# Gate matmuls of a recurrent block as three passes on rounded high and low parts

**Trace summary.** How to read it: one execution, slowest core, us unless ns; L and a number is a source line. 1 busy time by engine, 2 the same in 40 slices (tenths; PEclk the granted TensorE clock), 3 DMA queues, 4 the chain that set the end, 5 groups by cost and what they waited for, 6 DMA issues and landing times.

```text
span 2642.2 us, 39672 instructions
## 1 busy us (share of the span) xinstructions
PE 2567.1 (97%) x14786; PEld 2507.0 (95%) x14786; DVE 1637.4 (62%) x3085; ACT 678.9 (26%) x1043; POOL 651.7 (25%) x379
## 2 busy tenths in 40 slices
PE   8999999999999999999999999799999999999998
PEld 6999999999999999999998888699999999999998
DVE  5788778568557567576588999736343343343344
ACT  5333224131101101001035666503010010010113
POOL 1221221322222222222222222132322232223221
PEclk8999999999999999999999999899999999999999
DMA  7422222312222222222223111211111111111111
GB/s 260 147 75 72 72 76 74 124 41 86 59 80 76 63 75 71 64 82 61 67 84 112 40 40 39 72 58 41 40 47 41 40 40 47 40 40 40 42 45 71
DMA packets 260067, 181.23 MB, mean 69 GB/s; under 512 B 9109, under 2 KB 253589, under 8 KB 259094
## 3 DMA queue, kind: packets, MB, share of 16 engines
q1 hardware_dynamic: 258852, 169.99, 21.1%
q10 hardware_dynamic: 1138, 10.21, 1.0%
HBM read 165.48 MB, written 14.69 MB: 68 GB/s over the span
## 4 chain that ended last, share of the span: by engine, by line
PE 82%; DVE 12%; issue 4%; ACT 2%; DMA 0%; SPq 0%; DVEq 0%; POOL 0%; ACTq 0%; POOLq 0%
PE psum L627 77%; DVE mod_sum L1392 2%; PE psum L943 2%; DVE gated_f L1832 1%; PE mod_psum L654 1%; DVE h_lo L1425 1%; DVE x L1449 1%; DVE sumsq L1363 1%; DVE sumsq L1434 1%; DVE h_lo L1418 1%; DVE mod_sum L1387 0%; DVE s_bwd L1672 0%; DVE v_raw L1715 0%; PE psum L823 0%; DVE gated_b L1832 0%
## 5 line engine op out<-in xcount | busy, mean ns | idle before, releaser
L627 PE MATMUL psum<-h_hi,w_hi 128*128 128x384 f32 (+1 forms) x2880 | 673.6, 342 | 18.8 <-DVE gate_raw L1444 9.5
L582 POOL CAST w_hi<-w_raw 128x1024 fp32r<-128x1024 f32 x184 | 199.0, 1082 | 1906.6 <-PE psum L627 1087.1
L627 PE MATMUL psum<-h_hi,w_lo 128*128 128x384 f32 (+1 forms) x2880 | 659.4, 337 | 0.0
L627 PE MATMUL psum<-h_lo,w_hi 128*128 128x384 f32 (+1 forms) x2880 | 659.3, 337 | 0.0
L627 PEld LDWEIGHTS psum<-h_hi,w_hi 128*128 128x128 f32 x2880 | 514.9, 189 | 32.2 <-issue 10.5
L1449 DVE SCALAR_TENSOR_TENSOR x<-psum,mod,x 128x768 f32<-128x768 f32 (+2 forms) x432 | 238.7, 611 | 472.3 <-PE psum L627 472.3
L627 PEld LDWEIGHTS psum<-h_lo,w_hi 128*128 128x128 f32 x2880 | 518.4, 189 | 0.0
L627 PEld LDWEIGHTS psum<-h_hi,w_lo 128*128 128x128 f32 x2880 | 517.7, 189 | 0.0
L584 POOL TENSOR_TENSOR w_lo<-w_raw,w_hi 128x1024 fp32r<-128x1024 f32 x184 | 444.1, 2413 | 14.8
L1080 ACT ACTIVATE relu<-relu,bias 128x384 f32<-128x384 f32 x128 | 72.0, 610 | 1207.5 <-DVE relu L1504 1207.5
L627 PE MATMUL psum<-hid_hi,w_hi 128*128 128x384 f32 x1536 | 352.0, 337 | 2.8 <-DVE x L1449 2.8
(11 more groups left out here) (242 smaller groups left out, 1756.2 us busy)
## 6 DMA issues: line engine op xcount, KB each, us to landing
w_raw<-in_mlp_w SPq DMA_DIRECT2D x128, 512.0 KB, 4.1
mod_raw<-in_mod_w SPq DMA_DIRECT2D x160, 256.0 KB, 2.9
w_raw<-in_ab_w_in SPq DMA_DIRECT2D x24, 512.0 KB, 4.2
x_spill<-x ACTq DMA_DIRECT2D x2, 4608.0 KB, 13.1
w_raw<-in_lru_w_in SPq DMA_DIRECT2D x16, 512.0 KB, 4.2
x<-x_spill SPq DMA_DIRECT2D x2, 2880.0 KB, 9.4
x_rows<-in_x_sample SPq DMA_DIRECT2D x8, 512.0 KB, 6.9
scale_raw<-in_mod_w SPq DMA_DIRECT2D x2, 2048.0 KB, 15.4
```

The source lines that it names most:

```text
L582: pool.tensor_copy(w_hi[:, s, :], w_raw[:, s, :]).then_inc(hi_done, 1)
L627: mm = pe.matmul(psum[:, s, c, 0:end - c * CH], w, v[:, k, c * CH:end], start=(first and n == 0 and w is hi[k] and v is in_hi), stop=(last ...
```

**Timings so far.**

- median of three executions: 2644.48 us (2639.7 to 2644.95)
- profiled execution: its time / span in the trace: 2644.28 us / 2642.2 us
- TensorE matmul, weight load busy: 2567.1 us (97%), 2507.0 us (95%)
- VectorE, ScalarE, GpSimd busy: 1637.4 us (62%), 678.9 us (26%), 651.7 us (25%)
- gates on TensorE (L943): 192 records, first start 1429.8 us, last 1675.9 us
- 1490 to 1520 us, of 30: TensorE / VectorE / ScalarE / GpSimd busy: 29.05 / 26.75 / 19.19 / 4.10 us

**Reference program.**

```python
def block_diag_linear(x, w, bias):
    b, l, _ = x.shape
    y = jnp.einsum('blnc,ncd->blnd', x.reshape(b, l, LRU_BLOCKS, LRU_BS), w)
    return y.reshape(b, l, D_RNN) + bias

def rg_lru_dir(xc, wa, ba, wx, bx, lam, h0):
    r = jax.nn.sigmoid(block_diag_linear(xc, wa, ba))
    ig = jax.nn.sigmoid(block_diag_linear(xc, wx, bx))
    log_a = -LRU_C * r * jax.nn.softplus(-lam)
    a = jnp.exp(log_a)
    mult = jnp.sqrt(-jnp.expm1(2.0 * log_a))
    return linear_scan(a, mult * (ig * xc), h0)

# layer 1
gate_in, x_in = jnp.split(h @ lru_w_in[o].astype(f32), 2, axis=-1)
xc = centred_dwconv(x_in, lru_conv_w[o].astype(f32), lru_conv_b[o].astype(f32))
h_f, s_f = rg_lru_dir(xc, ...)                 # forward
h_b, s_b = rg_lru_dir(jnp.flip(xc, 1), ...)    # backward
mix = (jax.nn.gelu(gate_in) * (h_f + jnp.flip(h_b, 1))) @ lru_w_out[o].astype(f32)
```

**Change tried.** Each gate's weights `gate_w` are split by GpSimd into `gate_hi` and `gate_lo`, and `xc` by ScalarE into `xc_hi` and by VectorE into `xc_lo`. Each gate is then three passes over the three banks, as in the projections. The parts of the next block's `xc` are made in the middle of a block: the high part behind ScalarE's exponentials, the low part ahead of VectorE's output gate; those of the first block are made right behind its convolution. The weights of a block are loaded once those of the block before are split, where they waited for its gates.

```diff
@@ -215,6 +215,10 @@
         CTX0 = LPAD + LAT + RPAD
         xin = sb("xin", [CTX0 + LPAD + CTX + RPAD], tables_at)
         gate_w = sb("gate_w", [4, P], tables_at + 4 * 1160)
+        gate_hi = sb("gate_hi", [4, P], None, F32R)
+        gate_lo = sb("gate_lo", [4, P], None, F32R)
+        xc_hi = tile_at(9, "xc_hi", F32R)
+        xc_lo = sb("xc_lo", [TOK], mod_raw_at, F32R)
 
         par_rows = sb("par_rows", [2, P], t_at[0])
         ws_rows = sb("ws_rows", [HEADS, P], t_at[1])
@@ -328,6 +332,10 @@
         y_rstd_ready = sem("y_rstd_ready")
         q_dec_ready = sem("q_dec_ready")
         xc_ready = sem("xc_ready")
+        xc_part_hi = sem("xc_part_hi")
+        xc_split = sem("xc_split")
+        gate_part_hi = sem("gate_part_hi")
+        gate_split = sem("gate_split")
         gate_landed = sem("gate_landed")
         heads_passed = sem("heads_passed")
         out_passed = sem("out_passed")
@@ -533,7 +541,7 @@
 
             def load_gates(b):
 
-                sp.wait_ge(mini_done, at(b, BLK_MINIS, AT_MIX[1].minis))
+                sp.wait_ge(gate_split, at(b, 1, 1))
                 for d in range(2):
                     for j, name in enumerate(("lru_gate_a_w", "lru_gate_x_w")):
                         src = a[name][0, d, ds(b, 1)].rearrange("a c d -> (a c) d")
@@ -568,6 +576,7 @@
         @block.gpsimd
         def _(pool):
             pool.nop().then_inc(split_done, 2)
+            pool.nop().then_inc(gate_split, 1)
             pool.memset(ones[:], 1.0).then_inc(ones_set, 1)
             pool.memset(eps[:], EPS).then_inc(ones_set, 1)
             pool.memset(one[:], 1.0).then_inc(ones_set, 1)
@@ -599,7 +608,30 @@
             for n in range(EARLY_DVE, EARLY):
                 early_low(n)
             split(outs, 1)
-            with pool.Fori(outs + 1, UNITS // 2) as i:
+            blocks = AT_MIX[1].units // 2
+            with pool.Fori(outs + 1, blocks + 1) as i:
+                split(i, 0)
+                split(i, 1)
+
+            def split_gates(b):
+                pool.wait_ge(gate_landed, at(b, 64, 64))
+                pool.wait_ge(mini_done, at(b, BLK_MINIS, AT_MIX[1].minis))
+                pool.sem_inc(passed, 1)
+                pool.tensor_copy(gate_hi[:], gate_w[:]).then_inc(gate_part_hi, 1)
+                pool.wait_ge(gate_part_hi, at(b, 1, 1))
+                pool.tensor_tensor(gate_lo[:], gate_w[:], gate_hi[:].bitcast(F32), ALU.subtract).then_inc(gate_split, 1)
+
+            with pool.Fori(0, KT - 1) as b:
+                split_gates(b)
+                for s in range(2):
+                    pool.wait_ge(raw_landed[s], b * 16 + (blocks + 2) * 16)
+                    pool.wait_ge(unit_done, b * 2 + (2 * blocks + 2 + s - 1))
+                    pool.sem_inc(passed, 1)
+                    pool.tensor_copy(w_hi[:, s, :], w_raw[:, s, :]).then_inc(hi_done, 1)
+                    pool.wait_ge(hi_done, b * 2 + (2 * blocks + 2 + s + 1))
+                    pool.tensor_tensor(w_lo[:, s, :], w_raw[:, s, :], w_hi[:, s, :].bitcast(F32), ALU.subtract).then_inc(split_done, 1)
+            split_gates(KT - 1)
+            with pool.Fori(blocks + KT, UNITS // 2) as i:
                 split(i, 0)
                 split(i, 1)
 
@@ -937,10 +969,12 @@
                 for j, (d, kind) in enumerate(GATE_ORDER):
                     s = take_set(None, 0, I1 + LAST_GATES + j) if last else take_set(b, BLK_ITEMS, I1 + BLK_GATES + j)
                     if j == 0:
-                        pe.wait_ge(gate_landed, at(b, 64, 64))
-                        pe.wait_ge(xc_ready, b + 2)
-                    for c in range(BANKS):
-                        last_mm = pe.matmul(psum[:, s, c, 0:CH], gate_w[:, 2 * d + kind, :], xc[:, c * CH:(c + 1) * CH], start=True, stop=True)
+                        pe.wait_ge(gate_split, at(b, 1, 2))
+                        pe.wait_ge(xc_split, at(b, 1, 1))
+                    for w, v in ((gate_hi, xc_hi), (gate_hi, xc_lo), (gate_lo, xc_hi)):
+                        for c in range(BANKS):
+                            last_mm = pe.matmul(psum[:, s, c, 0:CH], w[:, 2 * d + kind, :], v[:, c * CH:(c + 1) * CH],
+                                                start=(w is gate_hi and v is xc_hi), stop=(w is gate_lo))
                     last_mm.then_inc(mini_done, 1)
 
             project(None, 0, I1, 0, U1, *norm_waits(2)).then_inc(unit_done, 1)
@@ -1227,6 +1261,10 @@
                     last = act.activation(t, t, ACT.Identity, bias=bias[:, 0, c:c + 1])
                 last.then_inc(xin_ready, 1)
 
+            def xc_high(b):
+                act.wait_ge(xc_ready, b + 2)
+                act.activation(xc_hi[:], xc[:], ACT.Copy).then_inc(xc_part_hi, 1)
+
             def mix_high(k):
                 act.wait_ge(h_passed, k + 1)
                 act.activation(h_hi[:, k, 0:TOK], mix[:, k, :], ACT.Copy).then_inc(part_hi, 1)
@@ -1258,6 +1296,8 @@
                 if last_block:
                     for k in range(DVE_LOW):
                         mix_high(k)
+                else:
+                    xc_high(b + 1)
                 for d in range(2):
                     act.wait_ge(under_root, at(b, 2, d + 1))
                     act.activation(work[d][:], work[d][:], ACT.Sqrt, scale=-1.0)
@@ -1275,6 +1315,7 @@
                     act.activation(table_hint[:], eps[:], ACT.Sigmoid).then_inc(act_exp, 1)
 
             conv_bias(None, 0)
+            xc_high(0)
             with act.Fori(0, KT - 1) as b:
                 lru_block(b, False)
             lru_block(KT - 1, True)
@@ -1788,6 +1829,10 @@
                         after(done)
                 last.then_inc(xc_ready, 1)
 
+            def xc_low(b):
+                dve.wait_ge(xc_part_hi, at(b, 1, 1))
+                dve.tensor_tensor(xc_lo[:], xc[:], xc_hi[:].bitcast(F32), ALU.subtract).then_inc(xc_split, 1)
+
             def output_gate(b, last_block):
 
                 if last_block:
@@ -1823,6 +1868,7 @@
                     dve.scalar_tensor_tensor(out=work[d][:], in0=rate[d][:], scalar=2.0, in1=rate[d][:],
                                              op0=ALU.subtract, op1=ALU.mult).then_inc(under_root, 1)
                 if more:
+                    xc_low(b + 1)
                     output_gate(b, False)
                 else:
                     mix_low(0, DVE_LOW)
@@ -1865,6 +1911,7 @@
             steps.enter(None, 6)
             convolution(0)
             steps.leave(1)
+            xc_low(0)
             input_out(1, None, 1, 1)
             dve.wait_ge(x_spilled, 32)
             with dve.Fori(0, KT - 2) as b:
```

**Estimate beforehand.** VectorE and TensorE were taken to bound the recurrent stage in turn, 34.4 us a block. Seven blocks -1.4, the first about +2.0, the last about -1.2: sum -0.6 us, so 2643.8 us, range 2639.5 to 2649.

**Effect.** The edit hardly moved the run time (+0.28%).

The changed kernel takes 2650.68 us in the median against 2643.99: 1.0028 of the time before, with a 95% interval of 1.0020 to 1.0036. It is slower by about 7 us. One of its seventeen executions took 12 ms: the median counts it (2649.8 us without it), the ratio leaves it out.

The account below looks back on a forecast made before the run.

Parts of the forecast that it names:

- the steady block: Recurrent stage, each of seven blocks: earlier gates against added VectorE and GpSimd work, -0.6 to +0.5 us, centre -0.2.
- the first block: Start of the recurrent stage: gates wait at the convolution's end, both parts come on top, about 2.0 us after gate savings.
- the two blocks behind it that it counted as steady: Recurrent stage: no term of their own; counted among the seven blocks at centre -0.2 us each.
- the last block: End of the recurrent stage: its gates stand on the chain and give back about 1.2 us.
- that kind of hold for the gate weights: Convolution's start: GpSimd's subtraction can eat the gain; such a one held a VectorE product from 1.35 to 2.87 us.
- The way named as strongest for the other side: Each block: GpSimd's subtraction holds VectorE 1.2 us, ScalarE's copy delays the roots; about 0.9 growth, 2651 us; slower 0.14.

**Why the prediction was wrong.**

The prediction was 2643.8 us, no change, with a range to 2649; measured are 2650.7 and a ratio of 1.0028. Its account of the steady block was near; three terms of its sum failed: the first block, the two blocks behind it that it counted as steady, and the last block. TensorE's clock was left out of all of them. Below, the stage is the recurrent one, from the reciprocals that open it to the output projection (279.4 us before, 288.2 after); a release is the moment at which VectorE frees the PSUM set that the next gates wait for, and a period runs from one release to the next.

**The main cause.** The change puts two steps between the first convolution and the first gates, and it fills VectorE's waits in every block with two things: the low part of the input (1.35 us) and GpSimd's hold on the convolution (1.0 us). Of the 8.8 us that the stage grew, 4.5 lie ahead of the first release, 3.9 in the two periods behind it and 0.4 in the next four. With the first block's gates alone put back to full fp32 the stage fell from 288.2 to 282.8 us and the kernel to 2644.9 (ratio 1.0012); with GpSimd's gate subtraction alone cut to two columns, which leaves out the rest of the low parts, the stage fell to 282.1; with both the stage took 278.0 and the kernel 0.9988 (0.9978 to 0.9998) of the time before. Of the first two falls 1.4 and 1.1 us lie behind the last release, where the clock at the last gates differed, and 4.0 and 5.0 ahead of it.

**The first block: mis-sized, +2.0 predicted, +4.5 measured up to the first release of the PSUM set.** The prediction added the high part (1.2) and the low part (1.35) and took off what the gates save. The high part took 1.17, but the low part 3.49, because GpSimd's split of the next projection's weights started 0.06 us ahead of it and held it for 2.1. The prediction had named that kind of hold for the gate weights, but did not look for what GpSimd does at the start of the stage. With GpSimd made to wait for the low part, it took 1.36 and the gates started 2.13 us earlier. The gates also saved nothing here: after 4.9 us of waiting TensorE ran them at the lower clock, 0.50 granted, and the first took 3.26 us where it took 2.22 before, which shows in the period behind.

**The steady block: right in kind, centre -0.2 predicted, +0.1 measured.** The projection was said to start 0.4 to 0.6 us earlier, held by the rate_f sigmoid; it started 0.34 earlier and waited 0.68 for that sigmoid. A gate, said to give 0.4, gave 0.3 at the full clock (5.1 us for three, 6.07 before). VectorE was said to have 1.24 and 1.11 us of waits to spare; the low part and the hold (1.0 us, 1.2 at most feared) used them up, and the period went from 34.38 to 34.46 with VectorE on the chain all the way round. With either the hold or the low part taken away alone it fell to 34.03. The Trainium skill's page "SBUF — State Buffer", section "SBUF: two separate sides", says that VectorE and GpSimd share one pair of ports, which an operation keeps to its end while the other blocks, where VectorE reads two SBUF inputs or runs in a two-port mode. The trace agrees: the low part, whose two inputs are both in SBUF, ended 1.2 us behind GpSimd's subtraction, and the convolution's first two operations, 1.07 us alone, took 2.09. These read one tensor from SBUF, so by the page it would be the two-port mode; no run shows in which mode they ran.

**Two blocks that the prediction counted as steady were not: +2.4 and +1.5.** In the first period behind the first release the hold was 1.3 us (2.36 instead of 1.07), the low part came on top, and the gates ran partly at the lower clock. In the second, TensorE waited 2.7 us for the PSUM set, and the gate that followed ran at a granted clock of 0.50 and took 3.0 us instead of 1.7. Of the second and later periods in the traces of the changed kernel and of the variants that keep its three passes, those behind a wait of 2.7 us met the lower clock and lasted 35.7 to 36.5 us; those behind 1.8 or less kept the full clock and lasted 34.0 to 34.5. The prediction read TensorE's time as free or saved; here the time it saved became waiting, and the longest waits were followed by the lower clock. That the wait alone brings it is not shown. The Trainium skill's page "TensorE: Matmul & The Clock Gate", section "What's actually happening", describes the same two levels, the lower one following idleness. The trace agrees in that: 0.50 behind the 2.7 us.

**The last block: -1.2 predicted, 0.0 measured** (61.38 and 61.41 us from the last release to the end of the stage, in one profiled execution of each kernel). Its last two gates do stand on the chain, but behind a wait of 9 us. Their 18 passes ran at 0.50 and took 6.13 us; before, their 12 records took 5.93 at a mean clock of 0.69. Sized at full clock, the gain was not there. It came in four of the six variants, two of which leave this block as it is: the lower clock ended while these gates ran, they took 4.7 to 5.2 us, and the stretch 60.0 to 60.3. So the term hangs on how long the lower clock lasts there.

**The way named as strongest for the other side** gave 2651 us, near what came, but for another reason: growth of 0.9 in every block through GpSimd's hold and through roots that ScalarE computes later. The hold came, but no wait of VectorE for a root shows, and four of the six periods grew by 0.1 only.

**The passes are not to blame.** With all parts made and waited for but the gates as full fp32 matmuls of the high parts, the kernel took 2665.7 us.

Open is why the lower clock comes back for one block in one kernel and for three in another before it stays away, and when it ends at the last gates. That several runs end a few us off what their stage gives belongs to the rest of the kernel, which was not studied.

**What to carry to other kernels.**

Work taken from one engine is paid for by the engines that prepare it: add up what the others do in one round of the loop, with the operations of another engine that hold them, before counting the saving. Price the first and the last round apart from the steady one, with the clock and the neighbours that the trace shows there. An engine that saves time but is not waited for only waits longer, and for TensorE that wait can cost the clock of the work behind it (here 6.5 us instead of 5.1 for three gates behind a wait of 2.7).

**What was not expected of the hardware.**

Each of the six times that TensorE waited 2.7 us for the PSUM set (in the changed kernel, in that with the first block's gates in fp32 and in that with GpSimd's weight split held back), the wait was followed by a granted clock of 0.65 to 0.71 over the next 4.9 us; waits of 1.8 us and less (mostly 1.7, 1.3 and 0.9) were followed by 1.00. After 2.3 us, with the gates as fp32 matmuls of the high parts, both were seen: four blocks at 0.65, two at 1.00. Holding GpSimd's weight split back started the first gates 2.1 us earlier and yet made the stage no shorter (288.9 us against 288.2): two more blocks met the lower clock, and their periods were 1.7 and 1.3 us longer.

Cutting GpSimd's subtraction from 512 elements to 8 took it from 1.63 us to 0.53, and the convolution's first two operations beside it then took 1.09 us, near the 1.07 that they take alone.
